# One core, a long block: the scan's x and y turned by VectorE in 32x32 blocks and by transfers, and 512-column products first

## The chip, the cores and the metric

The kernel runs on one core of a Trainium2 chip. The metric is the device time of one execution in microseconds. TensorE multiplies, VectorE and ScalarE work element by element, GpSimd does the same more slowly and also issues transfers, and SyncE issues most of the transfers of weights.

## The reference

Two blocks of a network over 256 tokens of 2048 channels, in f32. The first has a Mamba-2 mixer with a chunked scan, attention over a memory, and a feed-forward part; the second has a sparse and a forgetting attention and another feed-forward part. The change is in the scan of the first. For each of 8 groups (8 heads of 64 channels each, 128 states):

```python
z, xbc, dt = jnp.split(h @ w_in, ...)
xbc = silu(causal_conv4(xbc))                      # over tokens
xs, bm, cm = jnp.split(xbc, ...)
xdt = xs * dt[..., None]
cb = einsum('bclgn,bcsgn->bgcls', cm, bm)
y_diag = einsum('bgjcls,bcsgjp->bclgjp', cb[:, :, None] * decay, xdt)
y_off = einsum('bclgn,cbgjpn,bgjcl->bclgjp', cm, prev, jnp.exp(a_cs))
y = y_diag + y_off + xs * d_skip
y = rmsnorm(y * silu(z), norm_g)
return y @ w_out
```

## The kernel before

Every large product is made of f32 pieces in two parts: a weight tile w is split into w_hi (ScalarE, line 814) and w_lo = raw - w_hi (VectorE, line 1952), and an activation in the same way into hT_hi and hT_lo. Weights come in quads, a fourth of a unit each, 1 MB as a rule, through four buffers: SyncE loads quad q when VectorE is done with quad q - 4, ScalarE makes w_hi when TensorE is done with quad q - 4, VectorE makes w_lo behind it, and TensorE waits for w_lo.

The scan's group loop (`group(g, prev)`, written once for each engine) goes over 8 groups; turns 1 to 6 are a hardware loop. For TensorE one group is: the products for B and C (`half_unit`, 4 quads of 8 pairs), those for x (`half_unit`, 4 quads of 16 pairs), and those for z (`up`, 4 quads). `half_unit` gives channels on partitions and tokens along the row; for every 128-channel chunk and each of two 128-column halves f it issues a product of 512 columns (w_hi with hT_hi and hT_lo side by side) and one of 256 (w_lo with hT_hi). It is also used in the second block's input products, near 1570 to 1775 us of the trace.

The convolution works along tokens, so x is needed with channels on partitions; the scan needs it with tokens on partitions, and the output product needs y with channels on partitions again. So x and y are turned. In group g, for the group before:

- `back_xs` (line 1570): after quad 1 of the B/C products TensorE turns x in eight 128x128 pieces into the banks T0 and T1. VectorE's `xs_back` reads them: xdt = x * dt (line 2207), yg = x * d_skip (line 2208), bd = xdt * dte (line 2212).
- `scan` (lines 1576 and 1586): after quad 0 of the x products, `off_diagonal` waits for bd, `diagonal` for xdt and for the decays m. VectorE's `gather` adds the parts and multiplies by silu(z) (lines 2218 to 2227), `squared` sums squares (2232, 2234).
- `turn_y` (line 1482): after the last quad of the x products TensorE turns the gated result in eight pieces into T2 and T3, and ScalarE's `y_out` (line 947) copies them, times the norm's gain, to `bigc`, which the output product reads.
- `cb_products` (lines 1561 and 1562), after quad 0 of the z products, waits for B and C: VectorE's six taps (line 2092), then ScalarE's silu (line 1006).

GpSimd's part of a group is `exponents` (lines 700 to 710), from the moment the scan before it is done (line 715): a load of 1 MB, two operations of 128x1024 and one of 128x2048. The last group's turns stand among the output product's parts (`down("wout", ...)`).

## Time and profile before

| | us |
|---|---|
| median of three runs (2655.5 to 2656.17) | 2655.84 |
| profiled execution | 2655.89 |
| its span on the core | 2654.3 |
| TensorE busy | 2635.7 |
| VectorE busy | 1792.8 |
| ScalarE busy | 1332.8 |
| GpSimd busy | 187.3 |
| one turn of the group loop | 61.19 |

Busy shares are averages over stages with different limits. The span is some 1.6 us shorter than the execution's time. In the views, a row of a timeline gives the start in the span, the duration, and in brackets the idle time ahead of it with what ended it; xN merges N instructions.

### The profile page before, as it was taken

Reading aid. Unit: us, or ns where it says so; the run is one execution under the profiler, and the core shown is the slowest. Engines: PE = TensorE matmul, PEld = TensorE weight load, DVE = VectorE, ACT = ScalarE, POOL = GpSimd, SP = SyncE. Lnnn points to the kernel's source line nnn. Section 1 sums busy time; section 2 is a strip of 40 time slices with the busy share of each in tenths; the row PEclk is TensorE's granted clock in tenths of the full one; section 3 lists DMA queues with packets and bytes.
Section 4 is the critical chain, followed back from the end, with each engine's and each line's share of the span. In section 5 each row is a group of like instructions: output and inputs, shape, how many; then the busy total and the mean of one; then the engine's idle time right before and its main releaser. Section 6 shows DMA issues by size and latency. Waiting matters only on the chain.

```text
span 2654.3 us, 38550 instructions
## 1 busy us (share of the span) xinstructions
PE 2635.7 (99%) x14234; PEld 2251.4 (85%) x14234; DVE 1792.8 (68%) x2227; ACT 1332.8 (50%) x1683; POOL 187.3 (7%) x169
## 2 busy tenths in 40 slices
PE   9999999999999999999999999999999999999998
PEld 8888888888888888888888888888888888888887
DVE  6988888854767676767644576765566767676444
ACT  6555555444666545455544464444465454554443
POOL 2322222200000000000000010210000000000000
PEclk9999999999999999999999999999999999999999
DMA  8556665575445555555655575555555555555552
GB/s 247 188 187 193 201 198 189 172 284 194 154 167 183 194 183 194 185 192 187 222 190 192 172 230 181 159 170 195 188 176 190 190 190 190 190 190 206 191 195 105
DMA packets 253866, 504.45 MB, mean 190 GB/s; under 512 B 15398, under 2 KB 111882, under 8 KB 233568
## 3 DMA queue, kind: packets, MB, share of 16 engines
q1 hardware_dynamic: 248880, 476.81, 53.9%
q0 software_dynamic: 4672, 26.08, 2.7%
q8 instruction: 49, 0.80, 0.1%
q10 hardware_dynamic: 240, 0.56, 0.1%
q14 instruction: 25, 0.20, 0.0%
HBM read 499.12 MB, written 4.28 MB: 190 GB/s over the span
## 4 chain that ended last, share of the span: by engine, by line
PE 96%; DVE 1%; ACT 1%; issue 0%; SPq 0%; DMA 0%; POOL 0%; POOLq 0%; ACTq 0%; DVEq 0%
PE PB L1356 14%; PE T L1356 14%; PE T L1714 12%; PE PB L1714 11%; PE PB L1550 11%; PE T L1717 6%; PE PB L1717 6%; PE PB L1551 5%; PE PB L1301 4%; PE PB L1303 4%; PE PB L1302 4%; PE T L1586 1%; PE T L1647 1%; DVE hT L1981 1%; DVE w_lo L1952 0%
## 5 line engine op out<-in xcount | busy, mean ns | idle before, releaser
L1952 DVE TENSOR_TENSOR w_lo<-raw,w_hi 128x2048 fp32r<-128x2048 f32 (+3 forms) x468 | 1051.6, 2254 | 571.4 <-ACT w_hi L814 569.6
L814 ACT ACTIVATE w_hi<-raw 128x2048 fp32r<-128x2048 f32 (+3 forms) x468 | 869.3, 1859 | 878.8 <-PE T L1356 385.7
L1714 PE MATMUL T<-hT,w_hi 128*128 128x512 f32 x1408 | 489.7, 391 | 0.0
L1714 PE MATMUL PB<-hT,w_hi 128*128 128x512 f32 x1280 | 444.6, 391 | 0.0
L1550 PE MATMUL PB<-hT,w_hi 128*128 128x512 f32 x1184 | 423.8, 401 | 0.6 <-DVE w_lo L1952 0.6
L1717 PE MATMUL T<-hT,w_lo 128*128 128x256 f32 x1408 | 394.3, 280 | 0.0
L1717 PE MATMUL PB<-hT,w_lo 128*128 128x256 f32 x1280 | 358.4, 280 | 0.0
L1551 PE MATMUL PB<-hT,w_lo 128*128 128x256 f32 x1184 | 332.1, 280 | 0.0
L1714 PEld LDWEIGHTS T<-hT,w_hi 128*128 128x128 f32 x1408 | 263.4, 187 | 58.0
L1356 PE MATMUL PB<-w_hi,hT 128*128 128x512 f32 x1120 | 304.5, 390 | 1.5 <-DVE w_lo L1952 1.5
L1356 PE MATMUL T<-w_hi,hT 128*128 128x512 f32 x1120 | 302.7, 391 | 0.0
L1714 PEld LDWEIGHTS PB<-hT,w_hi 128*128 128x128 f32 x1280 | 239.4, 187 | 52.5
L1550 PEld LDWEIGHTS PB<-hT,w_hi 128*128 128x128 f32 x1184 | 222.4, 188 | 56.0 <-issue 2.0
L1717 PEld LDWEIGHTS T<-hT,w_lo 128*128 128x128 f32 x1408 | 266.1, 189 | 0.1
L1356 PEld LDWEIGHTS PB<-w_hi,hT 128*128 128x128 f32 x1120 | 209.4, 188 | 45.0 <-issue 1.9
L1356 PEld LDWEIGHTS T<-w_hi,hT 128*128 128x128 f32 x1120 | 209.9, 188 | 43.3 <-issue 0.3
L1717 PEld LDWEIGHTS PB<-hT,w_lo 128*128 128x128 f32 x1280 | 241.9, 189 | 0.0
L1301 PE MATMUL PB<-w_hi,hT 128*128 128x512 f32 (+2 forms) x576 | 225.3, 391 | 4.4 <-DVE hT L1981 4.0
L1551 PEld LDWEIGHTS PB<-hT,w_lo 128*128 128x128 f32 x1184 | 223.7, 189 | 0.8 <-issue 0.5
L1303 PE MATMUL PB<-w_hi,hT 128*128 128x512 f32 (+2 forms) x576 | 219.7, 381 | 0.0
L1302 PE MATMUL PB<-w_lo,hT 128*128 128x512 f32 (+2 forms) x576 | 219.4, 381 | 0.0
L2092 DVE SCALAR_TENSOR_TENSOR big<-u,cols,big 128x255 f32 (+4 forms) x298 | 153.5, 574 | 19.6 <-ACT big L1118 7.6
(318 smaller groups left out, 2494.0 us busy)
## 6 DMA issues: line engine op xcount, KB each, us to landing
raw<-in_ffn_w_up_dram SPq DMA_DIRECT2D x88, 1024.0 KB, 5.1
raw<-in_w_up_dram SPq DMA_DIRECT2D x88, 1024.0 KB, 5.1
raw<-in_ssd_w_in_dram SPq DMA_DIRECT2D x64, 1024.0 KB, 5.7
raw<-in_ffn_w_down_dram SPq DMA_DIRECT2D x44, 1024.0 KB, 4.8
raw<-in_w_down_dram SPq DMA_DIRECT2D x44, 1024.0 KB, 4.8
raw<-in_w_in_dram SPq DMA_DIRECT2D x40, 1024.0 KB, 5.2
raw<-in_ssd_w_out_dram SPq DMA_DIRECT2D x32, 1024.0 KB, 4.9
raw<-in_ssd_w_in_dram SPq DMA_DIRECT2D x64, 256.0 KB, 3.3
```

What stands on the lines that cost most here:

```text
L814: nc.scalar.activation(dst, src, ACT.Copy).then_inc(hi_ready, 1)
L1301: nc.tensor.matmul(o, h, wh[:, c, :], start=(j == first and c == 0), stop=False)
L1302: nc.tensor.matmul(o, h, wl[:, c, :], start=False, stop=False)
L1303: ins = nc.tensor.matmul(o, l, wh[:, c, :], start=False, stop=(j == last and c == 3))
L1356: ins = nc.tensor.matmul(acc[tt][nb][:, :], a, w[:, j, nb * BLK:(nb + 1) * BLK], start=(first and j == 0 and a is h and w is w_hi), stop=( ...
L1550: nc.tensor.matmul(o[:, :], wh[:, c, s], both, start=(k == 0), stop=False)
L1551: ins = nc.tensor.matmul(o[:, 0:L], wl[:, c, s], hT_hi[:, k, :], start=False, stop=(k == KC - 1))
L1586: ins = nc.tensor.matmul(T[2 + c][rows_, h * HD:(h + 1) * HD], ssd_m[:, h, c * P + r * HD:c * P + (r + 1) * HD], xdt[:, c, h * HD:(h + 1) ...
L1714: ins = nc.tensor.matmul(banks[f][:, :], wh[:, c, s], both, start=(k == 0), stop=False)
L1717: ins = nc.tensor.matmul(banks[f][:, 0:L], wl[:, c, s], hT_hi[:, k, :], start=False, stop=(k == KC - 1))
L1952: V.tensor_tensor(dst, src, h.bitcast(F32), ALU.subtract).then_inc(lo_ready, 1)
L2092: return V.scalar_tensor_tensor(dst[:, shift:L], src[:, 0:L - shift], w, dst[:, shift:L], ALU.mult, ALU.add)
```

## The change

Turns by TensorE go for groups 0 to 6, and stay for the last group (`back_last_xs`, `turn_last_y`). In their place:

- VectorE's `turn_x(g)`, at the end of group g between two w_lo, transposes each 32x32 block of x (`V.transpose`, four of 128x256). GpSimd's `move_x(g)` stores the result to a DRAM buffer in two transfers and loads it back in eight, which puts the blocks where the turned x wants them.
- `xs_back(g)`, at its old place in the next group, waits for the loads instead of TensorE's banks, and works in 16 products of 128x128, since the channels lie in an order of 32s.
- VectorE's `turn_y(g)`, behind `squared`, transposes the gated result (two of 128x512), and GpSimd's `move_y(g)` moves it in 16 transfers inside the SBUF to `bigc`. ScalarE's `y_out` goes. The norm's gain is multiplied in when the output product's activations are made (`y_round`, `y_rest`), for VectorE in two instructions of 128 columns instead of one of 256.
- `half_unit` issues the two 512-column products of a chunk first, then the two of 256 columns, in the group loop and in the second block.

```diff
+            def move_x(g):
+                pool.wait_ge(x_turned, g + 1)
+                nc.gpsimd.tensor_tensor(vb[:, 1001:1002], half[:, 0:1], half[:, 1:2], ALU.add)
+                for tt in range(TT):
+                    pool.dma_start(xs_d[:, tt * BLK:(tt + 1) * BLK], u[:, tt * BLK:(tt + 1) * BLK]).then_inc(x_stored[tt], 16)
+                for tt in range(TT):
+                    pool.wait_ge(x_stored[tt], g * 16 + 16)
+                    nc.gpsimd.tensor_tensor(vb[:, 1002 + tt:1003 + tt], half[:, 0:1], half[:, 1:2], ALU.add)
+                    for a in range(4):
+                        pool.dma_start(yt[32 * a:32 * (a + 1), tt * BLK:(tt + 1) * BLK].rearrange("j (b e) -> j b e", b=4),
+                                       bass.AP(xs_d.tensor, tt * BLK + a * P, [[4 * L, 32], [32 * 4 * L, 4], [1, P]]))\
+                            .then_inc(x_moved[tt], 16)
+            def move_y(g):
+                pool.wait_ge(y_turned, g + 1)
+                for a in range(4):
+                    for b in range(4):
+                        pool.dma_start(bigc[32 * b:32 * (b + 1), bass.ds(g * 4, 4), 64 * a:64 * (a + 1)],
+                                       yt[32 * a:32 * (a + 1), :].rearrange("p (k b e) -> p b k e", k=4, b=4)[:, b])\
+                            .then_inc(y_moved, 16)
+                pool.wait_ge(y_moved, g * 256 + 256)
+                pool.wait_ge(yt_free, g + 1)
+                nc.gpsimd.tensor_tensor(idle[:, 14:15], half[:, 0:1], half[:, 1:2], ALU.add).then_inc(yt_free, 1)
...
+            with nc.gpsimd.Fori(0, GROUPS - 2) as i:
+                next_exponents(i)
+                move_y(i)
+                move_x(i + 1)
...
                         for f in range(2):
                             s = slice(f * P, (f + 1) * P)
-                            o = PB[2 * pair + f]
-                            nc.tensor.matmul(o[:, :], wh[:, c, s], both, start=(k == 0), stop=False)
-                            ins = nc.tensor.matmul(o[:, 0:L], wl[:, c, s], hT_hi[:, k, :], start=False, stop=(k == KC - 1))
+                            nc.tensor.matmul(PB[2 * pair + f][:, :], wh[:, c, s], both, start=(k == 0), stop=False)
+                        for f in range(2):
+                            s = slice(f * P, (f + 1) * P)
+                            ins = nc.tensor.matmul(PB[2 * pair + f][:, 0:L], wl[:, c, s], hT_hi[:, k, :], start=False, stop=(k == KC - 1))
...
-                if prev:
-                    y_out(g - 1, g)
...
+            def xs_back(g):
+                for tt in range(TT):
+                    dve.wait_ge(x_moved[tt], g * 64 + 64)
+                    for dst, factor in ((xdt, dt[:, tt, :]), (yg, d_skip)):
+                        for r in range(2):
+                            for s in range(2):
+                                ins = V.tensor_tensor(in_heads(dst[:, tt, :], r, s), x_rows[:, tt, r, s], by_pair(factor, g, r), ALU.mult)
+                        if dst is xdt and tt == 0:
+                            own(ins)
+                            V.tensor_tensor(heads(bd), heads(xdt[:, 0, :]), by_head(dte, g), ALU.mult).then_inc(bd_ready, 1)
+                ins.then_inc(xdt_ready, 1)
...
                 if prev:
                     squared(g - 1)
+                    turn_y(g - 1)
...
                 lo_next(1)
+                if nxt:
+                    turn_x(g)
                 lo_next(2)
```

TensorE, group loop, before, around `back_xs` between quad 1 and quad 2 of the B/C products (PB0 and PB1 are the two banks, T0 and T1 those of the turned x):

```order
L1550 MATMUL PB1<-hT,w_hi 128x512
L1551 MATMUL PB1<-hT,w_lo 128x256
L1287 REGISTER_ALU
L1570 MATMUL T0<-ident,big 128x128 x4
L1287 ISA
L1570 MATMUL T1<-ident,big 128x128 x4
L1544 REGISTER_ALU
L1550 MATMUL PB0<-hT,w_hi 128x512
L1551 MATMUL PB0<-hT,w_lo 128x256
L1550 MATMUL PB1<-hT,w_hi 128x512
```

The same engine after the change, across the border of quad 0 and quad 1 of the same products (1611 and 1614 are the lines of the two products):

```order
L1611 MATMUL PB0<-hT,w_hi 128x512
L1611 MATMUL PB1<-hT,w_hi 128x512
L1614 MATMUL PB0<-hT,w_lo 128x256
L1614 MATMUL PB1<-hT,w_lo 128x256
L1606 REGISTER_ALU
L1611 MATMUL PB0<-hT,w_hi 128x512
L1611 MATMUL PB1<-hT,w_hi 128x512
L1614 MATMUL PB0<-hT,w_lo 128x256
L1614 MATMUL PB1<-hT,w_lo 128x256
```

The turns have gone, and products of one size stand in pairs.

VectorE, group loop, after the change, from the first pieces of `xs_back` (2303 is its products' line, 2306 that of bd, 2015 that of w_lo); before, the same place holds five operations of 128x512 that read T:

```order
L2303 TENSOR_TENSOR x<-big,vb 128x4x32 x2
L2303 ISA
L2303 TENSOR_TENSOR x<-big,vb 128x4x32 x2
L206 ISA
L2306 ISA
L2306 TENSOR_TENSOR big<-x,vb 128x512
L2303 ISA
L2303 TENSOR_TENSOR x<-big,small 128x4x32 x2
```

And further on in the same turn, `turn_y` ahead of the w_lo that the z products' quad 1 needs (2341 ends `squared`):

```order
L2339 ISA vb 128x1
L206 REGISTER_ALU
L2341 TENSOR_TENSOR vb<-vb 128x2
L206 REGISTER_ALU
L2349 STREAM_TRANSPOSE big<-x 128x16x32 x2
L2012 REGISTER_ALU
L2015 TENSOR_TENSOR w_lo<-raw,w_hi 128x2048
```

GpSimd, its whole loop before:

```order
L715 TENSOR_TENSOR idle<-half 128x1
L700 ISA
L700 DMA x<-acsT_d 128x2048
L702 ISA
L706 ISA
L706 TENSOR_TENSOR x<-x,vb 128x8x128
L706 ISA
L706 TENSOR_TENSOR x<-x,vb 128x8x128
L708 REGISTER_ALU
L709 TENSOR_TENSOR idle<-half 128x1
L710 TENSOR_SCALAR x<-x 128x2048
```

and the end of its loop after the change, behind the same exponents and sixteen transfers of y (line 741):

```order
L741 DMA big<-big 32x4x64
L744 ISA
L746 TENSOR_TENSOR idle<-half 128x1
L724 TENSOR_TENSOR vb<-half 128x1
L726 DMA xs_d<-u 128x512 x2
L729 TENSOR_TENSOR vb<-half 128x1
L731 DMA big<-xs_d 32x4x128 x4
L729 TENSOR_TENSOR vb<-half 128x1
L731 DMA big<-xs_d 32x4x128 x4
```

x's way goes through this queue, behind y's sixteen transfers and their landing.

## Rows read from the trace of the kernel before

**Rows 1.** Page: parts 1 and 5 (busy us, mean ns)

```profile
PE 2635.7 (99%) x14234; PEld 2251.4 (85%) x14234; DVE 1792.8 (68%) x2227; ACT 1332.8 (50%) x1683; POOL 187.3 (7%) x169
...
L1550 PE MATMUL PB<-hT,w_hi 128*128 128x512 f32 x1184 | 423.8, 401 | 0.6 <-DVE w_lo L1952 0.6
...
L1550 PEld LDWEIGHTS PB<-hT,w_hi 128*128 128x128 f32 x1184 | 222.4, 188 | 56.0 <-issue 2.0
```

**Rows 2.** Windows, one group: busy us (instructions), clock, DMA share, GB/s

```profile
201.32:262.51 61.19, 61.19 (x375) 52.05 (x374) 51.92 (x59) 32.62 (x35) 13.85 (x6) 1.00 0.59 188
```

**Rows 3.** TensorE's timeline at a hook: start us, duration us, engine, line

```profile
206.97 1.03 PE L1570 MATMUL T<-ident,big 128*128 128x128 f32 x8
207.76 0.48 PE L1550 MATMUL PB<-hT,w_hi 128*128 128x512 f32 x1
208.08 0.28 PE L1551 MATMUL PB<-hT,w_lo 128*128 128x256 f32 x1
208.19 0.39 PE L1550 MATMUL PB<-hT,w_hi 128*128 128x512 f32 x1
```

**Rows 4.** Timeline of TensorE: first and last of 22 pairs, and of 28

```profile
149.83 0.40 PE L1550 MATMUL PB<-hT,w_hi 128*128 128x512 f32 x1
...
157.61 0.40 PE L1550 MATMUL PB<-hT,w_hi 128*128 128x512 f32 x1
...
1665.94 0.40 PE L1550 MATMUL PB<-hT,w_hi 128*128 128x512 f32 x1
...
1675.65 0.39 PE L1550 MATMUL PB<-hT,w_hi 128*128 128x512 f32 x1
```

**Rows 5.** Timeline of VectorE in that turn of the group loop

```profile
206.28 2.29 DVE L1952 TENSOR_TENSOR w_lo<-raw,w_hi 128x2048 fp32r<-128x2048 f32 x1 [1.90 <-ACT w_hi L814]
...
211.33 0.69 DVE L2207 TENSOR_TENSOR x<-T,vb 128x512 f32<-128x512 f32 x1
...
214.57 4.48 DVE L1952 TENSOR_TENSOR w_lo<-raw,w_hi 128x2048 fp32r<-128x2048 f32 x2
...
221.29 2.29 DVE L1952 TENSOR_TENSOR w_lo<-raw,w_hi 128x2048 fp32r<-128x2048 f32 x1 [0.85 <-ACT w_hi L814]
...
232.74 3.87 DVE L1952 TENSOR_TENSOR w_lo<-raw,w_hi 128x2048 fp32r<-128x2048 f32 x1
236.54 6.29 DVE L2092 SCALAR_TENSOR_TENSOR big<-u,cols,big 128x255 f32<-128x255 f32 x6
...
251.33 0.28 DVE L2191 COPY vb<-T 128x128 f32<-128x128 f32 x1
```

**Rows 6.** Timeline of TensorE: scan, and B/C products (L1561)

```profile
219.15 1.02 PE L1576 MATMUL T<-big,vb 128*128 128x512 f32 x2
...
245.51 0.59 PE L1561 MATMUL T<-big 128*128 128x256 f32 x2
```

**Rows 7.** Timeline of ScalarE in the same turn

```profile
242.87 0.64 ACT L1006 ACTIVATE big<-big 128x512 f32<-128x512 f32 x1 [7.23 <-DVE big L2092]
243.40 1.55 ACT L947 ACTIVATE big<-T,cols 128x256 f32 x4
...
258.90 1.06 ACT L1027 ACTIVATE big<-big 128x1024 f32<-128x1024 f32 x1
```

**Rows 8.** Timeline of GpSimd: that turn, and a burst of three issues

```profile
222.28 1.35 POOL L715 TENSOR_TENSOR idle<-half 128x1 f32<-128x1 f32 x1 [41.22 <-PE T L1586]
...
236.65 5.59 POOL L710 TENSOR_SCALAR x<-x 128x2048 f32<-128x2048 f32 x1
...
529.29 1.57 POOL L725 DMA_DIRECT2D big<-in_mem_dram  x3
```

**Rows 9.** Transfers (KB, median us to landing), and windows as in rows 2

```profile
raw<-in_ssd_w_in_dram SPq DMA_DIRECT2D x64, 256.0 KB, 3.3
...
257.00:262.00 5.00, 5.00 (x24) 4.14 (x23) 3.91 (x7) 3.88 (x4) 0.00 (x0) 1.00 0.22 51
262.00:267.00 5.00, 5.00 (x29) 4.28 (x29) 3.57 (x4) 3.70 (x4) 0.00 (x0) 1.00 1.05 346
```

More of the change, by code:

```diff
@@ new lines, in _, with next_exponents @@
+            nc.gpsimd.tensor_tensor(idle[:, 14:15], half[:, 0:1], half[:, 1:2], ALU.add).then_inc(yt_free, 1)
+            def next_exponents(g):
+                pool.wait_ge(tf[3], g + (TB["ssd"][3] + 1))
+                nc.gpsimd.tensor_tensor(idle[:, 0:1], half[:, 0:1], half[:, 1:2], ALU.add)
+                exponents(g + 1)
+            exponents(0)
+            move_x(0)
+            with nc.gpsimd.Fori(0, GROUPS - 2) as i:
+                next_exponents(i)
+                move_y(i)
+                move_x(i + 1)
@@ L863, in down_rest, with y_round, wout_first, wout_rest @@
                         nc.scalar.activation(hT_hi[:, j, :], chunk(src, i * 4 + (4 + j)), ACT.Copy).then_inc(xs_hi, 1)
+            def y_round(j, k):
+                nc.scalar.activation(as_tokens(hT_hi[:, j, :]), y_tokens(chunk(bigc, k)), ACT.Copy, scale=col("ssd_norm_g", k))\
+                    .then_inc(xs_hi, 1)
+            def wout_first():
+                act.wait_ge(quad_used, 4 * U_WOUT - 3)
+                act.wait_ge(y_moved, 256)
+                for j in range(4):
+                    y_round(j, j)
+            def wout_rest():
+                with nc.scalar.Fori(0, DI // P // 4 - 1) as i:
+                    for j in range(4):
+                        hi(i * 4 + 4 * (U_WOUT + 1), i * 16 + landed(U_WOUT + 1), j)
+                        y_round(j, i * 4 + (4 + j))
             def square_bank(n, tt, nb, src, scratch, each=None):
@@ L1588, in diagonal, with scan, turn_last_y @@
                     ins.then_inc(tf[2 + c], 1)
-            def scan(g):
-                off_diagonal(g)
+            def scan(g, last=False):
+                off_diagonal(g, last)
                 diagonal(g)
-            def turn_y(g):
-                pe.wait_ge(yg_ready, g + 1)
-                turn_block(2, [g * 2 + (tb[2 + b] + 1) for b in range(2)], yg)
+            def turn_last_y():
+                pe.wait_ge(yg_ready, GROUPS)
+                turn_block(2, [tb[2 + b] + GROUPS for b in range(2)], yg)
             def group(g, prev):
@@ L1602, in group @@
                     pe.wait_ge(xs_joined[1], g)
-                    half_unit(q, range(4), lambda j: (quad(w_hi, j, 2 * NST), quad(w_lo, j, 2 * NST)), 0, {1: late(back_xs)})
+                    half_unit(q, range(4), lambda j: (quad(w_hi, j, 2 * NST), quad(w_lo, j, 2 * NST)), 0, {})
                     pe.wait_ge(proj_evac, g + (E_Z - 1))
@@ L1615, in group @@
                     pe.wait_ge(proj_evac, E_BC)
-                half_unit(q + 4, (2, 3), both_wide, 0, {3: late(turn_y)} if prev else {2: lambda: (cumulative_sums(), turn_bc0())})
+                half_unit(q + 4, (2, 3), both_wide, 0, {} if prev else {2: lambda: (cumulative_sums(), turn_bc0())})
                 pe.wait_ge(xs_joined[0], g + 1)
@@ L1939, in _ @@
             V = nc.vector
-            marks = iter(range(1, idle.shape[1]))
+            marks = iter(range(1, 14))
             def signal(semaphore):
@@ L2199, in decayed, with turn_x, by_pair, in_heads @@
                 ins.then_inc(m_ready, 1)
+            def turn_x(g):
+                dve.wait_ge(xc_ready, g + 1)
+                for k in range(4):
+                    ins = V.transpose(xct[:, k], xc[:, k, :].rearrange("p (t i) -> p t i", i=32))
+                ins.then_inc(x_turned, 1)
+            def by_pair(a, g, r):
+                return a[:, bass.ds(g * HPG, HPG)].rearrange("p (k r) -> p k r", r=2)[:, :, r].unsqueeze(2).broadcast_to([P, 4, 32])
+            def in_heads(a, r, s):
+                return a.rearrange("p (k r s i) -> p r s k i", k=4, r=2, s=2)[:, r, s]
@@ L2234, in squared, with turn_y @@
                 own(V.tensor_tensor(yssq[:, 0, :], yssq[:, 0, :], yssq[:, 1, :], ALU.add))
+            def turn_y(g):
+                dve.wait_ge(yt_free, g + 1)
+                out = yt.rearrange("p (b t i) -> p t b i", b=16, t=TT)
+                for tt in range(TT):
+                    ins = V.transpose(out[:, tt], yg[:, tt, :].rearrange("p (b i) -> p b i", i=32))
+                ins.then_inc(y_turned, 1)
+                dve.wait_ge(y_turned, g + 1)
             def group(g, prev, nxt):
@@ L2282, in _ @@
             with V.Fori(0, GROUPS - 2) as i:
-                own.enter(i, 8)
+                own.enter(i, 9)
                 group(i + 1, True, True)
@@ L2286, in _ @@
             group(GROUPS - 1, True, False)
-            xs_back(GROUPS - 1)
+            last_xs_back()
             decayed(GROUPS - 1)
-            gather(GROUPS - 1)
+            gather(GROUPS - 1, True)
             squared(GROUPS - 1)
```

116 lines of the change are left out of this document (69 added, 47 removed).

## The prediction

> **What bounds the kernel now.** I read the page's first part, then one turn of the loop over groups. TensorE is busy 2635.7 us of the 2654.3 us span, 99%, and VectorE 68% [rows 1]. So time taken from TensorE is time off the end, as long as nothing it waits for comes later than it does now. One turn of the group loop, from 201.32 to 262.51, takes 61.19 us; TensorE is busy for all of it at a granted clock of 1.00, the 2.4 GHz level, VectorE for 51.92, GpSimd for 13.85 [rows 2]. There VectorE has far less room than its 68% says. The change edits exactly this loop, seven turns of it, and the half_unit products that also run near 1570 to 1775 us.
>
> **TensorE: turns removed.** Eight 128x128 turns of x start at 206.97 and the next product at 207.76, so 0.79 us; the product behind them takes 0.32 us to its successor, 207.76 to 208.08 [rows 3], where it takes 0.24 otherwise (a pair's 0.354 [rows 4] less the 0.11 of its 256-column product, 208.08 to 208.19 [rows 3]). One hook costs 0.79 + 0.08 = 0.87 us, and the y hook turns as many pieces. Two hooks in each of seven groups: 14 x 0.87 = 12.2 us, all of it on TensorE's path. The last group keeps both.
>
> **TensorE: 512-column products first.** In the group loop 22 pairs (512 then 256 columns) run from 149.83 to 157.61, 0.3536 us a pair; the same function in another stretch runs 28 pairs from 1665.94 to 1675.65, 0.3468 us a pair [rows 4]. So the same instructions have two paces, 6.8 ns apart, and the function issues 1184 pairs [rows 1]: 8 x 64 + 7 x 32 = 736 in the group loop, 7 x 64 = 448 in the later stretch. The new order has the same columns, but each second 256-column product now stands behind a 256-column one instead of a 512-column one. No row shows that succession at this data type. The best it can do by the rows is the quick pace everywhere: 1184 x 0.0068 = 8.1 us at most, less because some stretches are quick already; I put the ceiling at 6.5. The other end is a loss: the distance behind a 256-column product is 0.11 us [rows 3], and a weight load is 0.19 us long and starts with the product ahead of it (188 ns on average) [rows 1], so if a load wanted 10 ns more than the short product gives, one more short gap a pair would cost 1184 x 0.010 = 12 us. I take a gain of 1.5 us outside the group loop, where TensorE is the bound beyond doubt (448 x 0.0068 = 3.0 at the most, half taken), and inside the loop up to 5 us (736 x 0.0068), which counts only where TensorE is not waiting.
>
> The Trainium skill ("TensorE: Matmul & The Clock Gate", LDWEIGHTS) gives a weight load as its columns over 1.2 GHz, an estimate of 107 ns for 128 columns. By that rule a load still fits under a 256-column product of 0.11 to 0.12 us, with little to spare, and the reorder would cost nothing; the record of a load here reads 0.19 us, so the rule and the row differ as lengths, and no row tells them apart as rates.
>
> **VectorE and GpSimd: what comes in.** By the order of the changed kernel, a turn of the group loop adds on VectorE 4 transposes of 128x256, 2 of 128x512, and 16 products of 128x128 in place of 4 of 128x512. No transpose by VectorE is in the trace. Bounds for one of 128x512: from zero cost beside other work (excluded, the engine does one thing at a time) to twice the 0.65 us that each of xs_back's five operations of 128x512 takes now (211.33 to 214.57) [rows 5]; I take 0.60, and 0.36 for 128x256, between that and the 0.28 of a 128x128 copy [rows 5]. So turn_x is 1.45 us and turn_y 1.2. For the small products the copy's 0.28 us is the upper end and a quarter of 0.65, 0.16, the lower; I take 0.2, since one starts before the last has quite ended. So 16 x 0.2 = 3.2 against 4 x 0.65 = 2.6. In all some 3.3 us more in 51.92 of 61.19: VectorE still fits, but its places matter.
>
> Three chains have to be followed, with the start of a group at 0 (201.32 in the trace).
> (a) *Until the scan.* Now xs_back runs from 10.0 (211.33) to 13.25 (214.57) and the scan starts at 17.83 (219.15) [rows 5, 6]. Afterwards the scan is due at 17.0 to 16.7. x leaves VectorE about 0.5 us ahead of the next group's start: ScalarE's silu of x ends at 259.96 [rows 7], then come 1.45 us of turns, and 1.5 us go with ScalarE's four y copies (243.40) [rows 7], so about 259.95; the group's start itself moves from 262.51 to about 260.5 with TensorE's savings. Then GpSimd works through, in order: a one-column operation, 2 stores of 256 KB, a one-column operation, 4 loads of 64 KB, again one such operation and 4 loads. An issue costs 0.56 us, a burst of three 1.57 [rows 8]. The one-column operation takes 1.35 us where it meets VectorE's w_lo: it starts at 222.28 and ends with w_lo of 221.29 at 223.6 [rows 5, 8]. Landings: 3.3 us for the 256 KB loads [rows 9]; the queues are full right behind the group's start, with a DMA share of 1.05 from 262 to 267 [rows 9], so I take 3.5 to 4.5. Sum, in good luck: first operation done at 0.8, store lands 4.4, just ahead of w_lo at 4.96 (206.28) [rows 5], four issues to 6.7, the next operation behind w_lo at 7.3, four issues to 9.6, x landed at 12.5, small products done by 14.5. In bad luck (the store lands after 4.96) the first load waits for w_lo to end at 7.3, the second for the next w_lo to 10.1, x lands at 15.5 to 16, and xdt is ready at 17 to 18. The scan itself is late by nothing or by 1 us.
> (b) *From there to the B/C products.* Behind xs_back on VectorE stand two w_lo, the joins, another w_lo, gather, squared, the new turn_y, w_lo and the six taps; behind the taps ScalarE's silu, and behind that cb_products on TensorE. Now silu ends at 243.51 and cb_products starts at 245.51 [rows 6, 7]: 2.0 us to spare. Afterwards TensorE comes 1.7 us (two hooks) plus up to 0.65 (96 pairs) earlier, at 41.8 to 42.4. VectorE in that stretch is slowed by GpSimd's exponents: w_lo 3.87 us instead of 2.29, the first taps 6.29 for six [rows 5], while GpSimd works at its exponents, to 242.24 [rows 8]. With x in time, gather still ends at 26.1, turn_y adds 1.2, part of it beside GpSimd's work; the taps end at 40.6 to 41.8 and silu at 41.3 to 42.5: TensorE waits 0 to 0.7 us. That is the forecast.
> (c) *y's own way* has room: y_turned at about 33, GpSimd free at 41, sixteen issues to 50, landed by 54, and x is asked for at 60; nobody reads y before the output product, and that product's added work (two small products of 128 columns for one of 256) has VectorE idle around it.
>
> The Trainium skill ("SBUF — State Buffer", the shared port pair) says that a VectorE operation with two SBUF inputs and a GpSimd operation exclude each other for a whole instruction, while one with a single input outside the two-port modes does not. The 3.87 and 1.35 us above (rows of this trace) agree on the first half; by the second half turn_y would run free beside GpSimd, which no row here can show; the sum would be 1.2 us a group better in (b) than where turn_y is held too.
>
> **The sum for the likeliest.** Transposes 12.2 less; reorder 5 + 1.5 less; waits in (b) 0.7 x 7 = 5 more, and 1 us for the first group and the seams. 2655.9 - 12.2 - 6.5 + 6 = 2643.2. The profiled execution took 2655.89 us (span 2654.3), within 0.1 us of the median of the three timed runs, so the sum needs no shift.
>
> **Rivals.**
> 1. *x comes late* (the other side: 2661). It needs the store to land after 4.96: then xs_back ends at 17 to 18 instead of 14.5, gather at 29, squared and turn_y run into all of GpSimd's exponents, the taps end at 44 to 44.6 and silu at about 45; TensorE waits 3 to 3.5 us a group. 7 x 3.4 = 24: 2655.9 - 12.2 - 6.5 + 24 = 2661, and to 2665 if every landing takes another 0.6 us. For it: DMA share 1.05 and 346 GB/s in 262 to 267 [rows 9]. Against it: the share in 257 to 262 is 0.22 [rows 9], so the store's first packets meet short queues. It decides from a store landing more than about 4.1 us after its issue. A mixture of good and bad turns gives 2652.
> 2. *Everything is hidden and every pair quick*: 2655.9 - 12.2 - 6.5 = 2637.
> 3. *The reorder costs*: 256-column products behind each other take 10 ns more: outside the loop 448 x 0.010 = 4.5, inside 7.4, of which the waits in (b) hide a part: 2643.2 + 6.5 + 8 = about 2658. If the reorder merely does nothing, the group loop is held by (b) anyway: 2643.2 + 1.5 + 1 = 2646.
> 4. *The change doesn't shorten TensorE's stream* is excluded by the order: the loop's turns are gone.
>
> **Chances.** Forecast with its neighbours (2638 to 2649): 0.50. Rival 2: 0.08. Mixture (2650 to 2658): 0.14. Rival 1 (2657 to 2668): 0.22. Rival 3: 0.06. The range for 8 in 10 runs from 2637 to 2662 and leaves out the upper part of rival 1 and what lies below rival 2; the likeliest case's own is 2638 to 2649. A measurement of this kernel tells 0.2%, some 5.3 us, from no change. Under 2650.5 lie the first two and a little of the mixture: 0.60; up to 2661.2 the rest of it, rival 3 and a quarter of rival 1: 0.24; above, 0.16.
>
> **What would show it.** The group's period should fall from 61.19 to about 59.4. In (a) GpSimd's second one-column operation should start before VectorE's first 128x2048 w_lo of the group, and the scan should follow its product without a gap. In (b) a wait of TensorE on ScalarE's silu of 0 to 0.7 us a turn, ahead of the B/C products; 3 us there is rival 1. Pairs of the reordered function: four products in 0.694 us; over 0.707 is rival 3. The forecast is wrong first of all if a DMA issue by GpSimd costs more than 0.56 us for these pieces of 256 and 512 bytes, or if a VectorE transpose costs much more than a copy.

## The result, and the profile after

The changed kernel takes 2674.74 us, the median of four runs (2673.84 to 2678.1), against 2656.01 of the kernel before (four runs, 2655.5 to 2656.92): ratio 1.0073, 95% interval 1.0061 to 1.0085. It is slower by 0.7%, 32 us above the forecast and 13 above the end of the range. The profiled execution has a span of 2673.0 against 2654.3, 18.7 more. All times below are of fast runs; one of the six runs of "Stores by SyncE" took 4010.85 us at a mean granted clock of 0.61 and is left out. Where the 18.7 us lie follows from the starts of the group loop's turns in the two timelines of TensorE:

| stretch | before | after | difference |
|---|---|---|---|
| to the start of turn 1 (the first with turns of x and y) | 78.95 | 79.46 | +0.5 |
| turn 1 | 61.19 | 67.25 | +6.1 |
| turns 2 to 6 | 305.93 | 319.39 | +13.4 |
| from turn 7 to the end | 2208.2 | 2206.9 | -1.3 |

Nearly all of the loss is in the loop's turns, and turn 1 has a third of it. The page's first part, answering to [rows 1] (us busy, share of the span, instructions):

```profile
PE 2631.3 (98%) x14122; PEld 2244.4 (84%) x14122; DVE 1816.7 (68%) x2386; ACT 1325.2 (50%) x1655; POOL 303.8 (11%) x380
```

TensorE's busy time fell only 4.4 us although 112 products of 128 columns are gone, and its share fell to 98%. The windows of turns 2 to 6 tell why; the columns are those of [rows 2]: length, busy us of PE, PEld, DVE, ACT, POOL with their instructions, granted clock, DMA share, GB/s. First the changed kernel:

```profile
146.71:211.39 64.68, 61.08 (x360) 51.36 (x358) 55.24 (x77) 31.15 (x31) 30.85 (x37) 0.97 0.65 203
211.39:277.30 65.91, 61.06 (x359) 51.18 (x358) 56.51 (x79) 31.15 (x31) 33.17 (x39) 0.97 0.66 208
277.30:337.30 60.00, 59.24 (x360) 49.97 (x359) 52.50 (x75) 31.14 (x31) 28.30 (x34) 1.00 0.66 209
337.30:400.83 63.53, 59.56 (x360) 50.04 (x358) 54.00 (x77) 31.15 (x31) 32.23 (x37) 1.00 0.66 206
400.83:466.10 65.27, 60.95 (x359) 51.21 (x358) 55.85 (x79) 31.13 (x31) 31.82 (x39) 0.97 0.66 210
sum 319.39, PE 301.88 PEld 253.76 DVE 274.10 ACT 155.71 POOL 156.37; mean PE 60.38 PEld 50.75 DVE 54.82 ACT 31.14 POOL 31.27
```

and the kernel before over its same five turns:

```profile
140.14:446.07 305.93, 305.93 (x1871) 260.18 (x1870) 259.55 (x291) 163.05 (x175) 68.18 (x30) 1.00 0.58 188
```

TensorE was never idle there; now it is idle for 319.39 - 301.88 = 17.5 us in five turns. One turn of the five takes 60.0, four take 63.5 to 65.9. In three the mean clock is 0.97. The waits in the same stretch (who waited for whom; us in all, times, longest):

```profile
DVE x L2303 <- DMA big<-xs_d: 23.9, 10, 5.2
...
PE T L1624 <- ACT big L1070: 9.2, 5, 2.8
PE T L1649 <- DVE x L2303: 8.2, 4, 2.2
```

So there are two waits, not one: the scan (L1649) waits for xs_back (L2303), which waits for x's transfers, and the B/C products (L1624) wait for ScalarE's silu (L1070). The chain that ended last goes, in the turn at 211.39, from x's transposes to the B/C products without once touching TensorE (start, us, what):

```profile
209.54 0.61 DVE u L2286 x2
...
210.67 1.03 POOL vb L724
211.70 4.81 DMA xs_d<-u
216.58 2.08 POOL vb L729
...
220.81 0.63 POOL vb L729
221.44 1.57 POOL big L731 x3
223.01 6.20 DMA big<-xs_d
...
247.55 3.65 DVE vb L2341
251.22 1.32 DVE big L2349 x2
```

Read it from the top: x is turned at 210.6, and its second half has landed 18.7 us later, at 229.3. In that time stand one store (4.81), a one-column operation that ends together with VectorE's w_lo (2.08; in a turn where it meets none it takes 0.19), eight issues, and a landing (6.20). Then VectorE works from 229 to 258 without a break, and one operation of 128x2 takes 3.65 us in it. The loop has a new circle (x turned, moved, multiplied, the rest of VectorE's turn, the next x turned), and the circle, not TensorE, sets the turn.

The first half of x's way in the two kinds of turn, GpSimd's timeline (start, us, row, [idle ahead, what ended it]). The slow turn, whose start is 211.39:

```profile
210.67 1.09 POOL L724 TENSOR_TENSOR vb<-half 128x1 f32<-128x1 f32 x1 [8.70 <-DVE u L2286]
211.70 1.13 POOL L726 DMA_DIRECT2D xs_d<-u  x2
216.58 2.08 POOL L729 TENSOR_TENSOR vb<-half 128x1 f32<-128x1 f32 x1 [3.75 <-DMA xs_d<-u]
218.60 2.21 POOL L731 DMA_DIRECT2D big<-xs_d  x4
```

The quick one, whose start is 277.30:

```profile
276.01 1.13 POOL L726 DMA_DIRECT2D xs_d<-u  x2
281.17 0.19 POOL L729 TENSOR_TENSOR vb<-half 128x1 f32<-128x1 f32 x1 [4.03 <-DMA xs_d<-u]
281.30 2.20 POOL L731 DMA_DIRECT2D big<-xs_d  x4
```

The store has landed 5.19 us after the turn's start in the slow turn and 3.87 after it in the quick one; in the other three slow turns it is 5.44 to 5.53. Between them, at 4.92, VectorE's w_lo begins, and the one-column operation that comes behind it ends with it, at 7.27. The store itself is no quicker there: from its issue to the operation that waits for it, it takes 4.9 to 5.2 us in all five turns. The quick turn is quick because TensorE had waited longest ahead of it (2.79 us before the B/C products), so that x was turned 2.4 us before the turn's start instead of 0.8. A slow turn can so buy a part of the next one's time.

VectorE meets x as follows, slow turn first (216.31 is the w_lo named above):

```profile
216.31 2.29 DVE L2015 TENSOR_TENSOR w_lo<-raw,w_hi 128x2048 fp32r<-128x2048 f32 x1 [1.20 <-ACT w_hi L859]
...
226.23 0.90 DVE L2303 TENSOR_TENSOR x<-big,vb 128x128 f32<-128x128 f32 x4 [4.84 <-DMA big<-xs_d]
...
245.24 2.26 DVE L2339 CUSTOM_DVE_ANT_0 big<-x 128x512 f32<-128x512 f32 x1
...
247.55 3.64 DVE L2341 TENSOR_TENSOR vb<-vb 128x2 f32<-128x2 f32 x1
251.22 1.31 DVE L2349 STREAM_TRANSPOSE big<-x 128x512 f32<-128x512 f32 x2
```

The clock took its part too. At 255.39 TensorE's last product of a quad starts, the B/C products only at 258.57 (2.79 us of idle time between them), and from 260.02 on the granted clock is 0.50, the 1.2 GHz level:

```profile
260.02:263.42 3.40, 3.40 (x10) 2.62 (x9) 3.04 (x4) 1.72 (x4) 2.70 (x5) 0.50 0.69 185
```

### The profile page after: what moved, and what is told of

It is laid out like the page before. It is cut to its first block, busy times and chain, and to the rows that moved or that the text cites. A ratio compares the mean times of both kernels' runs of the same rounds, so it can differ in the third digit from the quotient of the medians.

```text
span 2673.0 us, 38762 instructions
## 1 busy us (share of the span) xinstructions
PE 2631.3 (98%) x14122; PEld 2244.4 (84%) x14122; DVE 1816.7 (68%) x2386; ACT 1325.2 (50%) x1655; POOL 303.8 (11%) x380
## 4 chain that ended last, share of the span: by engine, by line
PE 79%; DVE 9%; issue 4%; DMA 4%; POOL 2%; ACT 2%; DVEq 0%; ACTq 0%; SPq 0%; POOLq 0%
PE PB L1418 14%; PE T L1418 14%; PE T L1777 12%; PE PB L1777 11%; PE T L1780 6%; PE PB L1780 6%; PE PB L1611 4%; DVE w_lo L2015 3%; PE PB L1363 2%; PE PB L1365 2%; PE PB L1364 2%; PE PB L1614 2%; DMA big<-xs_d 2%; DVE big L2173 2%; DMA xs_d<-u 1%
## 5 line engine op out<-in xcount | busy, mean ns | idle before, releaser
L1777 PE MATMUL PB<-hT,w_hi 128*128 128x512 f32 x1280 | 444.6, 391 | 0.0
L1611 PE MATMUL PB<-hT,w_hi 128*128 128x512 f32 x1184 | 376.4, 399 | 0.2 <-DVE w_lo L2015 0.2
L1780 PE MATMUL PB<-hT,w_lo 128*128 128x256 f32 x1280 | 358.4, 280 | 0.0
L1777 PEld LDWEIGHTS PB<-hT,w_hi 128*128 128x128 f32 x1280 | 239.4, 187 | 52.5
L1614 PE MATMUL PB<-hT,w_lo 128*128 128x256 f32 x1184 | 233.1, 278 | 0.0
L1611 PEld LDWEIGHTS PB<-hT,w_hi 128*128 128x128 f32 x1184 | 181.6, 189 | 4.2 <-issue 2.5
L1418 PE MATMUL PB<-w_lo,hT 128*128 128x512 f32 x560 | 157.0, 389 | 0.0
```

The source lines that it names most:

```text
L1418: ins = nc.tensor.matmul(acc[tt][nb][:, :], a, w[:, j, nb * BLK:(nb + 1) * BLK], start=(first and j == 0 and a is h and w is w_hi), stop=( ...
L1611: nc.tensor.matmul(PB[2 * pair + f][:, :], wh[:, c, s], both, start=(k == 0), stop=False)
L1614: ins = nc.tensor.matmul(PB[2 * pair + f][:, 0:L], wl[:, c, s], hT_hi[:, k, :], start=False, stop=(k == KC - 1))
L1777: ins = nc.tensor.matmul(banks[f][:, :], wh[:, c, s], both, start=(k == 0), stop=False)
L1780: ins = nc.tensor.matmul(banks[f][:, 0:L], wl[:, c, s], hT_hi[:, k, :], start=False, stop=(k == KC - 1))
```

## The experiments

Theory 1: x comes late, by its way through GpSimd and the DRAM. Theory 2: y's part, or the amount of VectorE's new work, is the cause. Besides, each gain was to be measured alone. "Landed" below is when xs_back could start, and times within a turn count from its start.

### The order of the products alone

```diff
 kernel before, half_unit
-  for f: 512-column product; 256-column product
+  for f: 512-column product
+  for f: 256-column product
```

> The kernel before with one edit: half_unit issues the two 512-column products of a chunk first. In the changed kernel four such products take 0.697 us (0.3484 a pair) where the kernel before has 0.3536 in the group loop. Theory 1 (the pace is the order's own): 736 x 0.0052 = 3.8 in the loop, some 1.2 outside it, 2655.9 - 5.0 = 2651. Theory 2 (the pace of the changed kernel comes from its other waits, or the gain is given back as waits of TensorE for w_lo): 2655 to 2656.

Measured: 2651.23 us (11 runs), ratio 0.9983 (0.9974 to 0.9992). A turn takes 60.74 instead of 61.19. TensorE's timeline in the group loop and in the stretch that had been quick ([rows 4]):

```profile
148.81 0.63 PE L1549 MATMUL PB<-hT,w_hi 128*128 128x512 f32 x2
149.28 0.39 PE L1552 MATMUL PB<-hT,w_lo 128*128 128x256 f32 x2
...
1664.78 0.63 PE L1549 MATMUL PB<-hT,w_hi 128*128 128x512 f32 x2
1665.25 0.39 PE L1552 MATMUL PB<-hT,w_lo 128*128 128x256 f32 x2
1665.47 0.63 PE L1549 MATMUL PB<-hT,w_hi 128*128 128x512 f32 x2
```

From one start of such a row to the next of its kind, two pairs take 0.69 to 0.70 in both; over long runs a pair takes 0.3484. The order brings one pace everywhere: 5.2 ns better than the slow one, 1.6 ns worse than the quick one. 4.6 us are the gain, and TensorE waits nowhere in turns 1 to 6 for it.

### GpSimd's waits without the one-column operations

```diff
 move_x
-  wait(x_turned); one-column operation
+  wait(x_turned)                     # carried by the address computation of the transfer
   2 stores                           # to a slot of their own for each group
   for tt:
-    wait(x_stored[tt]); one-column operation
+    wait(x_stored[tt])
     4 loads                          # in the order 1, 2, 3, 0
```

> The changed kernel, but GpSimd waits for x_turned and for each store in its queue, ahead of the transfer, and not on a one-column operation that VectorE's w_lo can hold up (the DRAM buffer has a slot for each group, and the loads of a half go in the order 1, 2, 3, 0). Theory 1 (x comes late through GpSimd): the store is issued about 1.1 us earlier and the loads do not stand behind a w_lo (5.19 to 7.22 after the group's start in a slow turn), so x lands 3 to 4 us earlier; of some 16 us of waits at the scan at most 3 remain, and of 12.4 us ahead of cb_products about half: 2674.7 - 13 - 6 = about 2656. Theory 2 (the y part is the cause): 2670 to 2675.

Measured: 2670.86 us, 4 less than the change, so theory 1's number was far off. The loads no longer stand behind w_lo, and TensorE's waits at the scan fell from 12.7 us in the whole trace (not the 16 that the expectation counts) to 5.4. But x was not 3 to 4 us earlier (in the turn below 12.8 instead of 14.9, its second half 16.7 instead of 18.0), and the waits ahead of the B/C products grew from 11.3 to 14.3. GpSimd's timeline in the turn at 144.14:

```profile
144.07 1.19 POOL L725 DMA_DIRECT2D xs_d<-u  x2 [9.07 <-DVE u L2284]
148.91 2.42 POOL L729 DMA_DIRECT2D big<-xs_d  x4 [3.65 <-DMA xs_d<-u]
```

The four loads' issues end at 151.33, and VectorE's first product with x starts at 156.98: a landing of 5.7 us.

### y's part left out

```diff
 turn_y
-  two transposes of 128x512
+  one transpose of 32 columns
 move_y
-  16 transfers of 32 KB
+  one transfer of 512 KB
```

> The changed kernel without y's turns: VectorE transposes 32x32 values instead of two of 128x512, and GpSimd issues one transfer of 512 KB instead of 16; so the output product reads other values. Theory 1 (x comes late): the waits at the scan stay (some 16 us), the waits ahead of cb_products lose the 1.35 us of turn_y in 7 turns: 2674.7 - 9 = about 2666. Theory 2 (y is the cause): both kinds of waits go, 2674.7 - 25 = about 2650.

Measured: 2676.11 us (two runs), no better than the change. y's part is not the cause: in turns 2 to 6 the waits at the scan stay (7.9 us, 8.2 in the change), and those ahead of the B/C products fall only from 9.2 to 7.2. Theory 1's 9 us did not come. Those five turns take 2.5 us less (316.84), but turn 1 takes 0.6 more and what is behind turn 6 takes 3.2 more, which no run explains.

### Loads of x that wait for no store

```diff
 move_x
-    wait(x_stored[tt]); one-column operation
-    4 loads from xs_d
+    4 loads from an input tensor
```

> The changed kernel, but the eight loads of x read another DRAM tensor of fixed values, and so wait for no store (the stores are issued as before, and only the first one-column operation stands ahead); the scan works on other values. Theory 1 (x comes late because of the way through the store and the operation behind it): x lands before 11 in every turn, the waits at the scan are gone, the waits ahead of cb_products halve: 2674.7 - 16 - 6 = about 2653, and with the clock at full level again 2651. Theory 2 (VectorE's load, 16 small products and turn_y, is the cause whenever x lands): the waits ahead of cb_products stay at 12 us or grow, 2662 or more.

Measured: 2647.56 us, ratio 0.9970 (0.9958 to 0.9983), 27 less than the change. Turns 2 to 6:

```profile
145.22:441.05 295.83, 295.37 (x1792) 250.27 (x1791) 271.09 (x380) 155.74 (x155) 146.53 (x169) 1.00 0.71 220
```

59.17 us a turn with all of VectorE's new work in it and TensorE idle for 0.5 in all. With x there at 9.9, xs_back ends at 14.1, the squares are over before GpSimd's exponents begin, and the 128x2 operation takes 0.16 us:

```profile
351.16 0.16 DVE L2339 TENSOR_TENSOR vb<-vb 128x2 f32<-128x2 f32 x1
```

The exponents cost VectorE time here too, only in another place, at w_lo and the taps behind `turn_y`. First this run, then the taps of the change in the turn at 211.39 (three of the six stand in either view):

```profile
352.78 2.72 DVE L2013 TENSOR_TENSOR w_lo<-raw,w_hi 128x2048 fp32r<-128x2048 f32 x1
355.43 6.28 DVE L2171 SCALAR_TENSOR_TENSOR big<-u,cols,big 128x255 f32<-128x255 f32 x3
...
254.86 1.50 DVE L2173 SCALAR_TENSOR_TENSOR big<-u,cols,big 128x255 f32<-128x255 f32 x3
```

Theory 1 holds, and the change's gains are real. Even here turn 1 takes 66.2, because x of group 0 is turned only 4.9 us after that turn's start.

### y alone

```diff
 kernel before + the new order of products
+  turn_y, move_y, the norm's gain in y_round and y_rest
   x: turned by TensorE, as before
```

> The kernel before with the new order of products and with y's part alone: VectorE's turn_y and GpSimd's 16 moves; x stays with TensorE. From e1_reorder_only (2651.2) 7 hooks of 0.87 us go: 2645.1 if nothing is late (theory 1: y's part costs nothing when x is in time, as e3 lets think). Theory 2: the chain of VectorE to the B/C products had 2.0 us of room before; the order takes 0.5, the hook 0.87, turn_y 1.35, so TensorE waits 0.7 us and up to 1.5 a turn there and the gain is given back: 2650 to 2655.

Measured: 2646.44 us (5 runs), ratio 0.9962 (0.9949 to 0.9976): the quickest of all, and faster than the kernel before. y's part gives 4.8 us of the 6.1 that TensorE saves. Turns 2 to 6:

```profile
139.46:439.36 299.90, 299.51 (x1831) 254.57 (x1830) 262.13 (x301) 155.78 (x155) 104.91 (x115) 1.00 0.64 201
```

Four turns take 59.85, 0.89 less than with the order alone (a hook was put at 0.87); one takes 60.51, with a wait of 0.4 us ahead of the B/C products, and turn 1 has one of 0.5. Theory 2 had a wait of 0.7 to 1.5 us in every turn; that did not come.

### x in one hop, on one queue and on two

```diff
 move_x
-  2 stores, 8 loads
+  16 transfers of 32 KB inside the SBUF, GpSimd's queue
```

> The changed kernel, but x goes from the transposed tile straight to its place inside the SBUF, in 16 transfers of 32 KB that GpSimd issues one behind the other (as y's), with no store, no wait for it and no one-column operation in between. Issues from 0.3 to 9.2 after the group's start. Theory 1 (the wait for the store and the operation behind it made x late): landed at about 12 to 12.5, scan in time, some 1 to 2 us of wait ahead of cb_products a turn: 2647.6 (x early) + 10 = about 2657. Theory 2 (transfers take 5.5 to 6 us whatever they are, because the DMA engines are full from the group's start on): landed at 15, 2668 or more.

Measured: 2666.66 us. Sixteen issues take 8.45 us, and in the slow turns x is there at 14.0, 5 us behind the last issue, nearer to theory 2's landing of 5.5 to 6. The scan waits up to 0.7, the B/C products up to 3.3. In the two of turns 2 to 6 in which x is there by 11.5 there is no wait; they come every second time.

```diff
 move_x, as in the last one
-  GpSimd 16
+  GpSimd 8, ScalarE's queue 8 (behind hi_next(2))
```

> As e6_one_hop, but ScalarE's queue issues 8 of the 16 transfers and GpSimd 8. Issues end at about 4.8 after the group's start, so x has landed by 8 to 10.5, where the run with x early had it by 9.9. Theory 1: no waits at the scan, under 0.5 us a turn ahead of cb_products: 2647 to 2650. Theory 2 (ScalarE's 3 us of issues delay w_hi and that TensorE): 2655 and more, with waits of TensorE for w_lo behind the group's start. Theory 3 (landings of 6 us under full DMA engines): x at 11, 2655.

Measured: 2663.92 us. ScalarE's timeline, in the turn at 269.30:

```profile
268.57 5.61 ACTq L1014 DMA_DIRECT2D big<-u  x8
274.31 1.06 ACT L855 ACTIVATE w_hi<-raw 128x1024 fp32r<-128x1024 f32 x1 [6.28 <-issue]
```

Its eight issues take 0.70 each, not 0.37, and its next w_hi starts 5.0 after the turn's start instead of 0.3; VectorE's w_lo and with them xs_back come late for that reason (13.5, with no wait for x ahead of it). This is theory 2, with one difference: in turns 2 to 6 TensorE doesn't wait for w_lo (in turn 1 it does, 3.9 us), but up to 3.2 us ahead of the B/C products.

### Half of the weights beside x

```diff
 SyncE, loads of the x products' weights (hardware loop)
-  4 transfers of 1 MB
+  4 transfers of 512 KB
```

> The changed kernel, but in the hardware loop the four 1 MB quads of weights of the x products are loaded only by half (the other half keeps an older weight, so the values differ), which takes 2 MB out of the stretch in which x moves. Theory 1 (the loads of x take 5.4 to 5.9 us from the last issue because the DMA engines are full): they take 4 or less, x lands 1.5 to 2 us earlier in both halves, and the waits at the scan fall from some 2.2 to under 0.5 us, those ahead of cb_products by 1 to 1.5: 2674.7 - 20 = about 2655. Theory 2 (the pieces of 512 bytes take that long by themselves): 2672 to 2675.

Measured: 2660.62 us, 14 less than the change, nearer to theory 1. No wait at the scan is left in turns 2 to 6; the B/C products still wait 0.7 to 2.1 us. The transfers of x, by the page's part on DMA issues (KB each, median us from issue to landing), in the change:

```profile
big<-xs_d POOLq DMA_DIRECT2D x56, 64.0 KB, 5.8
```

and in this run:

```profile
big<-xs_d POOLq DMA_DIRECT2D x56, 64.0 KB, 4.0
```

The landing depends on what else the DMA engines carry. The store's median fell too, from 5.9 to 4.5. In this run the share of the DMA engines is 0.90 over the first 16 us of the turn at 207.90, the stretch in which x travels; in the change it is 1.07 over the same stretch:

```profile
211.40:227.40 16.00, 16.00 (x93) 13.97 (x92) 9.32 (x11) 10.43 (x9) 8.40 (x13) 1.00 1.07 351
```

The Trainium skill ("DMA: Bandwidth & Descriptors", Anatomy of one DMA) gives a transfer from GpSimd's queue as 2.0 us and its bytes over 436 GB/s, an estimate of 2.2 us for 64 KB; the rows above are 4.0 and 5.8, and with more other traffic the figure is further off.

### Stores by SyncE, loads in wide rows

```diff
-  GpSimd: 2 stores, then 8 loads of 64 KB in pieces of 512 bytes
+  SyncE: 4 stores of 128 KB, between quads 1 and 2 of the x products' weights
+  GpSimd: one one-column operation, 2 loads of 256 KB in rows of 2 KB
```

> The changed kernel with another way for x: SyncE stores the transposed x in four transfers (one for each 32 partitions, laid out so that a token's 512 channels lie together) between two quads of weights, right when x is turned, and GpSimd then needs one one-column operation and two loads of 256 KB with rows of 2 KB, in place of two stores, three such operations and eight loads. Theory 1 (x was late by the store's late issue, the blocked operation and the count of issues): stores from -0.8 to 0.7, landed by 4.5, loads issued by 5.6, both halves landed at 9 to 10.5; the waits at the scan go, those ahead of cb_products fall under 1 us a turn: as the run with x early, 2646 to 2650. If the store lands after 4.9, the one-column operation stands behind w_lo to 7.2 and x is there at 12.5 to 13.5: 2655 to 2658. Theory 2 (whatever goes through DRAM while the weights stream takes 5.5 us a hop): 12 and more in every turn, 2658 or more.

Measured: 2663.82 us (median of five runs, 2662.07 to 2667.77). Neither theory fits alone: in two of turns 2 to 6 x is there at 10.5 and 11.4 and TensorE waits nowhere, in three at 13.7 to 14.1. In those the store came too late by a little, and the one operation stood behind w_lo again, the case that the expectation put at 2655 to 2658 (turn at 269.88):

```profile
275.08 2.07 POOL L732 TENSOR_TENSOR vb<-half 128x1 f32<-128x1 f32 x1 [12.78 <-DMA xs_d<-u]
```

x was there at 14.1, 5.7 us behind the issues, and TensorE waited up to 0.8 us at the scan and 2.1 to 3.5 ahead of the B/C products.

```diff
 as the last one
-  GpSimd: one-column operation, 2 loads
+  ScalarE's queue: 2 loads, behind w_hi of quad 0 of the x products
```

> As e9_sp_stores, but ScalarE's queue issues the two loads, behind its first w_hi of the x products (4.9 after the group's start), so that GpSimd has no part in x's way and VectorE's w_lo blocks nothing in it. Theory 1 (x in time is all that is missing): landed at 10 to 11, 2647 to 2651. Theory 2 (what ScalarE's issues cost, 0.7 us each in the run with two queues, comes back as late w_hi): 1.4 us a turn, 2655 or more.

Measured: 2654.72 us (11 runs), ratio 0.9994 (0.9985 to 1.0002): as the kernel before. Two issues cost ScalarE nothing that shows, and no wait at the scan is left in turns 2 to 6. x is there at 10.6 to 12.5 (two loads of 256 KB land after a median of 6.8), and the B/C products wait in four of five turns:

```profile
PE T L1623 <- ACT big L1069: 7.8, 4, 2.6
```

The Trainium skill ("SBUF — State Buffer", SBUF: two separate sides) advises a hardware queue, SyncE's or ScalarE's, where a GpSimd transfer is held up by VectorE. The step from the last run to this one, the loads from ScalarE's queue instead of GpSimd's and its one-column operation, gave 9.1 us, 2663.82 to 2654.72, which agrees in direction. But what VectorE's w_lo held up in these rows is that operation (2.07 us at 275.08). No row shows an issue held up: the four of the run without the operations took 2.42 us beside a w_lo (148.91), against 2.20 at 281.30.

### The exponents behind y's transfers

Over the nine kernels with the exponents at their old place (the change and the runs above, but for the order alone and y alone), turns 2 to 6, the wait ahead of the B/C products stands against the end of xs_back like this: 12 turns with an end by 15.7, wait 0 to 0.5; 33 turns with an end from 16.0 to 19.9, wait 0.7 to 3.5. In the first the 128x2 operation of `squared` takes 0.16 in 8 of 12, in the others 1.73 to 3.65, beside GpSimd's exponents. That doesn't make this meeting the cause of the wait, for the exponents cost VectorE about the same in both. In the change's turn at 211.39 the two squares and the 128x2 operation take 6.1 us more than in the run with x early, the w_lo and the taps behind them no more than elsewhere; with x early, in the turn at 322.78, the w_lo and the taps take 5.2 more. From the end of xs_back to the end of the taps it is 26.7 us in the one and 26.3 in the other, so a late x is passed on as it is. What moving them does was tried twice:

```diff
 GpSimd, per turn
-  exponents; y's 16 transfers
+  load for the exponents; y's 16 transfers; the exponents' operations
```

> The changed kernel with GpSimd's exponents (two operations with two SBUF inputs, one of 128x2048) behind the issues of y's transfers instead of ahead of them: they start at about 45 after the group's start, when VectorE's squares, turn_y and most taps are done. Theory 1 (a late xs_back pushes squared into GpSimd's exponents, where its 128x2 operation takes 3.65 us, and that is the wait of TensorE ahead of cb_products): squares take 0.69 each, the taps end 5 us earlier, and of the 12.4 us of waits ahead of cb_products at most 2 remain, while the waits at the scan stay: 2674.7 - 10 = about 2665; if x, turned earlier against the start of the next group than the wait allowed, comes later, 2668. Theory 2 (it is VectorE's own amount of work behind xs_back): 2674. Other side: the exponents end at 56 instead of 41.5 and ScalarE's decays wait, and with them the silu of x and its transposes, 2680 and more.

Measured: 2667.29 us, 7.4 less than the change, as the expectation had it with x late (2668). And the same with x's way by SyncE and ScalarE:

> As e10_sp_stores_act_loads (2654.7, x landed at 10.5 to 12.4, no wait at the scan but 12 us ahead of cb_products in all) with the exponents behind y's issues. Theory 1 (the collision of squared with the exponents is that wait): 2654.7 - 9 = about 2646, perhaps 2643, since nothing else is late. Theory 2 (VectorE's own amount of work): 2654. Other side, the decays late: 2658 and more.

Measured: 2654.18 us (11 runs), ratio 0.9992 (0.9983 to 1.0001), against 2654.72 with the exponents at their old place: no gain in all. In both the wait ahead of the B/C products is gone from the trace, as theory 1 said, since the taps now end 20.6 us behind xs_back. In its place, in the second kernel, over turns 2 to 6:

```profile
PE T L1654 <- DVE x L2308: 6.1, 5, 1.4
```

and VectorE's timeline shows where the meeting went:

```profile
245.04 4.49 DVE L2252 TENSOR_TENSOR u<-u,misc 128x1024 f32<-128x1024 f32 x1
...
249.98 4.30 DVE L2020 TENSOR_TENSOR w_lo<-raw,w_hi 128x1024 fp32r<-128x1024 f32 x1
```

These two take 1.23 and 1.21 elsewhere, so the meeting costs 6.3 us here. x is now turned 1.6 us behind the next turn's start instead of 0.8 ahead of it, and comes late by that. The exponents were moved, not taken away: the wait ahead of the B/C products is gone, and a shorter one at the scan has come. Turns 2 to 6 without and with the move (kernels of 2654.72 and 2654.18):

```profile
142.23:447.57 305.34, 297.57 (x1791) 251.14 (x1790) 274.33 (x382) 155.72 (x155) 108.23 (x115) 0.99 0.67 215
...
138.93:441.00 302.07, 295.83 (x1791) 250.48 (x1790) 274.88 (x381) 155.37 (x156) 109.03 (x115) 1.00 0.68 217
```

The circle through VectorE is a little shorter, 60.4 us a turn instead of 61.1, and turn 1 takes 60.2 instead of 63.4. So turns 1 to 6 gained 6.5 us in the profiled executions. Of them 4.8 are lost behind turn 6 (2210.1 us instead of 2205.3), all within 80 us of turn 7's start, where turn 7's scan waits (0.7 and 1.3 us), the output product's first quads wait longer for w_lo, and the mean granted clock is 0.97 from 501 to 561. What a kernel without any such meeting would take, no run shows.

## Why the prediction was wrong, point by point

- **Turns removed, 12.2 us.** Right, a hook is worth 0.89 where 0.87 was put; y's seven give 4.8 of 6.1 in the time, and with x early a turn takes 59.17 where the forecast had 59.4.
- **The order of the products, 6.5 us.** Right in mechanism, mis-sized: 4.6. The pace found is 0.3484, neither of the two that the trace showed; I had put the quick one, 0.347, as what the loop would reach.
- **What VectorE gets, 3.3 us a turn.** Right: 274.10 - 259.55 = 14.6 in five turns, 2.9 each, waits beside GpSimd included (with x early 11.5, 2.3 each). A transpose of 128x256 takes 0.40 (0.36 taken), one of 128x512 0.69 (0.60), a small product 0.2 (0.2).
- **(a), until the scan: the step that failed.** The sum "in good luck" was made the forecast, on the store landing 4.4 us into the turn and so just ahead of w_lo at 4.96. It landed at 5.19 to 5.53 in four of five turns. What was mis-sized is the landings. The store was put at 3.6 us (0.8 to 4.4) and took 4.9 to 5.2; GpSimd was ready for it at 0.3 to 0.4 in those turns, earlier than forecast, so with 3.6 it would have been in time. The loads were put at 3.5 to 4.5 and the sum took the low end; from the start of the last issue they took 6.0 for the first half of x (220.25 to 226.23) and 6.2 for the second (the chain's piece at 223.01). The trace's DMA share of 1.05 had been cited, as a reason for 4.5 at most; half of the weights beside x brought the loads to 4.0. The text named the deciding point, with 0.5 us of margin on a landing that was itself an estimate, and gave it 0.50 against 0.22. Together xs_back was done and xdt ready at 19.7, not 14.5, nor rival 1's 17 to 18. The two signs that the text names first for being wrong did not come: an issue by GpSimd took 0.55 us, and a transpose little more than was taken.
- **(b), the B/C products: 0.7 us a turn.** Where x is in time (x early) it is 0 to 0.4, so the step holds under its condition. Where x is late I had 3 to 3.5 us, and that wait only. There are two: at the scan some 2.1 in four turns of five, and ahead of the B/C products 0.8 to 2.8.
- **Rival 1 was the right case at the wrong price**, 2661 and at most 2665. Missing in it are 6 us for turn 1, which the forecast had under "1 us for the first group and the seams": x of group 0 is turned 4.2 us after the turn's start there, not 0.5 ahead of it. Missing too is the clock. In turns 2 to 6 TensorE is busy 301.88 us for the instructions that took 295.37 with x early, 6.5 us more, 5.9 of them in the three turns with a mean clock of 0.97.
- **(c), y's own way**, had room, as said: GpSimd was done with y and waited 6.6 to 8.7 us for x to be turned.
- Against the rows, the account closes: -12.2 for the turns, -4.6 for the order, +17.5 of idle TensorE and +6.5 of longer products, most at the lower clock, in turns 2 to 6 make +7.2; turn 1 gives 6.1 and the 2.2 that TensorE saves in it, 8.3; turn 7 waits 1.7 ahead of its B/C products, and 0.5 lie ahead of turn 1. In all 17.7 of the 18.7 us; the last 1.0 I can't assign.
- **What the forecast didn't see at all** is that the change closes a circle through VectorE. "VectorE still fits" (55.2 of 61.19) compared busy times. In turns 2 to 6 it was busy for 54.8 us a turn, and it also stood still for 4.8 us, waiting for its own result of the turn before, and for 3.1 us for ScalarE: 62.7 of the 63.9 us of a mean turn. With x early it was busy for as much, 54.2, and the turn took 59.2.

## What to carry to other kernels

When a step leaves the busiest engine and its result comes back to the second busiest, add up the whole circle (last product of this turn, every hop with its landing at the DMA share of that stretch, the in-order work up to the next) and compare that with the turn, not the busy times. Take a landing from rows of a stretch as full as the one it will fall into, and where a sum passes a blocking instruction by half a microsecond, price both sides. A change made of several parts should be tried in parts: here two of three were worth 9.4 us together (2655.81 to 2646.44), and the third cost 28 (2674.74).

## What the runs showed of the hardware

- A VectorE transpose wasn't held up by GpSimd (the 14 of 128x512 took 0.67 to 0.71 us each): the two at 251.22 took 1.31 us together beside GpSimd's 128x2048 operation (247.53 to 252.90), where the 128x2 addition just ahead took 3.64 instead of 0.16. The prediction had left open which.
- Four products in the order 512, 512, 256, 256 take 0.697 us in both stretches looked at, while the order 512, 256 has two paces (0.694 and 0.707 for four) that no run explains.
- ScalarE's queue took 0.70 us for an issue of 32 KB in 64 pieces of 512 bytes when it issued eight in a row, 0.41 to 0.57 for each of two of 256 KB, and ScalarE's next operation waited for them.
- After an idle time of 2.79 us between two products the granted clock was 0.50 for 3.4 us, beginning 1.4 us after the wait's end, though products ran back to back in between. The length of the wait alone doesn't tell: such a stretch also followed waits of 2.01 (at 168) and 2.12 us (at 448), and none followed those of 2.06 (231) and 2.20 (421).
- GpSimd's eight loads of 64 KB landed after a median of 5.8 us at a DMA share of 1.07, and after 4.0 with half of the weights beside them.
